# The first block of the first MLP computed by seven products, its early chunks included

## What was changed

`("m0", 0)` joins `FAST`. The input chunks of block 0 now come in the order 0, 4, 1, 5, 2, 6, 3, 7, and the first three of those are the early ones. The down product of the block becomes seven products. The banks of the input chunks change from `WIDE` (0, 1, 4, 5 in turn) to `in_bank`. The weights' load order has a form of its own for this block.

```diff
-FAST = (("m0", 1), ("m0", 2), ("m1", 0), ...
+FAST = (("m0", 0), ("m0", 1), ("m0", 2), ("m1", 0), ...
...
-            if (tag, b - 1) in FAST:
+            if (tag, b) == ("m0", 0):
+                out += ins[:5] + q[:4] + ins[5:6] + q[4:6] + ins[6:] + q[6:] + early
+            elif (tag, b - 1) in FAST:
...
+EARLY_KEYS = [("m0i", FF[j]) for j in range(EARLY)]
...
 def in_bank(tag, blk, c):
 
+    if (tag, blk) == ("m0", 0) and c < EARLY:
+        return EARLY_BANKS[c]
     return c if blk == 0 and c < 2 else 4 + c % 2
+
+
+def splits_at(tag, blk, c):
+
+    if (tag, blk) == ("m0", 0):
+        return c < 3 or c > 5
+    return c > 0 or (tag, blk - 1) in FAST
...
                 elif q == 0 and tag == "m0":
                     e.wait_ge(sem["br_lo"], 8)
+                elif q == 4 and tag == "m0":
                     e.wait_ge(sem["shift"], 4)
...
-                    if before[0] == "m0i" and before[1] < EARLY:
+                    if before in EARLY_KEYS:
                         e.wait_ge(sem["shift"], 1)
...
# TensorE, fast_block
                 for c in range(8):
-                    if blk == 0 and c == 0:
+                    if (tag, blk) == ("m0", 0) and c < EARLY:
+                        early_chunk(c, None if c else lambda: sums_wide(1))
+                        if c == 0:
+                            shift_rows()
+                        elif c == 1:
+                            shift_columns()
+                    elif (tag, blk, c) == ("m0", 0, EARLY):
+                        gemm([job(c)], x, lambda k: ("h2_lo", k + 1))
+                    elif blk == 0 and c == 0:
                         gemm([job(0), job(1)], x, ready, mid, 3)
...
# ScalarE, fast_block
-                    if c or (tag, blk - 1) in FAST:
+                    if splits_at(tag, blk, c):
                         hi()
-                    e.wait_ge(sem["mm"], NO[tag + "i", 8 * blk + FF[c]] + 1)
-                    if blk or k:
-                        e.wait_ge(sem["mlp_lo"], lows + 4 * k - 2)
-                    e.activation(x, ps(in_bank(tag, blk, c)), ACT.Relu).then_inc(sem["mlp_rr"])
+                    if (tag, blk) == ("m0", 0) and c < EARLY:
+                        e.wait_ge(sem["scaled"], c + 1)
+                        e.wait_ge(sem["shift"], 4)
+                        e.activation(x, x, ACT.Relu, bias=NS[:, 1, c:c + 1]).then_inc(sem["mlp_rr"])
+                        if c == 0:
+                            e.wait_ge(sem["mm"], NO[EARLY_KEYS[-1]] + 1)
+                    else:
+                        e.wait_ge(sem["mm"], NO[tag + "i", 8 * blk + FF[c]] + 1)
+                        if blk or k:
+                            e.wait_ge(sem["mlp_lo"], lows + 4 * k - 2)
+                        e.activation(x, ps(in_bank(tag, blk, c)), ACT.Relu).then_inc(sem["mlp_rr"])
...
# VectorE, fast_block
-                    if c or (tag, blk - 1) in FAST:
+                    if (tag, blk) == ("m0", 0) and c < EARLY:
+                        e.wait_ge(sem["h2_lo"], KT)
+                        e.wait_ge(sem["mm"], NO[EARLY_KEYS[c]] + 1)
+                        e.tensor_tensor(TMP[:, c % 2, :], ps(EARLY_BANKS[c]), SQ[:], ALU.mult).then_inc(sem["scaled"])
+                    if splits_at(tag, blk, c):
                         lo()
```

More of the change, by code:

```diff
@@ L41 @@
 SIDE = [("qb", n) for n in range(4)] + [("kb", n) for n in range(4)] + [("ga", n) for n in range(8)]
-FAST = (("m0", 1), ("m0", 2), ("m1", 0), ("m1", 1), ("m1", 2), ("m1", 3), ("m2", 0), ("m2", 1), ("m2", 2), ("m2", 3))
+FAST = (("m0", 0), ("m0", 1), ("m0", 2), ("m1", 0), ("m1", 1), ("m1", 2), ("m1", 3), ("m2", 0), ("m2", 1), ("m2", 2), ("m2", 3))
 FF = (0, 4, 1, 5, 2, 6, 3, 7)
@@ L799, in shift_rows @@
             def shift_rows():
-                e.wait_ge(sem["w_lo"], NO["m0i", EARLY - 1] + 1)
+                e.wait_ge(sem["w_lo"], NO[EARLY_KEYS[-1]] + 1)
                 open_bank(0)
                 for j in range(EARLY):
-                    src = raw(("m0i", j))[0]
+                    src = raw(EARLY_KEYS[j])[0]
                     for k in range(KT):
@@ L821, in early_chunk @@
             def early_chunk(j, mid=None):
-                gemm([(("m0i", j), EARLY_BANKS[j], ("scaled", j + 1))], B, lambda k: ("flo", FOLD["wo"] + k + 1), mid, 6)
+                gemm([(EARLY_KEYS[j], EARLY_BANKS[j], ("scaled", j + 1))], B, lambda k: ("flo", FOLD["wo"] + k + 1), mid, 6)
             def token_norm(tag, norm):
@@ L937, in mlp @@
                         job = ((tag + "i", i), WIDE[c % 4], ("mlp_rr", count(tag, i)))
[L938 to L949, removed]
+                        if i == 0:
                             gemm([job, ((tag + "i", 1), WIDE[1], ("mlp_rr", count(tag, 1)))], x, ready, mid, 3)
@@ L1482, in fast_block @@
                         e.activation(combo("S24", True, k), TMP[:, 3, :], ACT.Copy).then_inc(sem["mlp_hi"])
-                    if blk == 0 and c == 1 and (tag, 3) not in FAST:
+                    if blk == 0 and c == 1 and norm is not None and (tag, 3) not in FAST:
                         sqrt_wide(norm)
@@ L1550, in mlp @@
                         j, b = i % 4, WIDE[(16 * blk + n) % 4]
[L1551 to L1561, removed]
+                        if norm is None:
                             e.wait_ge(sem["mm"], NO[tag + "i", i] + 1)
@@ L2186, in fast_block @@
                         h_lo("S24", k, 4, x3)
-                    if blk == 0 and c == 1:
+                    if blk == 0 and c == 1 and norm is not None:
                         token_mean(tag, norm)
@@ L2209, in fast_block @@
                         y_read(tag, blk, ORDER[s // 2 - 1])
-                    if blk == 0 and s == 4 and (tag, 3) not in FAST:
+                    if blk == 0 and s == 4 and norm is not None and (tag, 3) not in FAST:
                         e.wait_ge(sem["sqrt"], NORM[norm] + 1)
@@ L2269, in mlp @@
                         if norm is None:
[L2270 to L2273, removed]
                             e.wait_ge(sem["mlp_rr"], count(tag, i))
```

## The computation

```python
# first block, MLP "m0"
h2 = modulate(rmsnorm(x, norm2_g[l]), shift2, scale2)     # h * (1 + scale) + shift
y = jnp.square(jax.nn.relu(h2 @ w_mlp_in[l])) @ w_mlp_out[l]
x = x + gate2[:, None, :] * y
```

## Where the time went without the edit

| What | Value |
|---|---|
| time, median of 3 | 1768.66 us (1768.35 to 1769.38) |
| the profiled execution | 1769.15 us, span 1767.3 us, granted clock 1.0 |
| PE busy | 1748.2 us, 99% |
| DVE busy | 1184.8 us, 67% |
| ACT busy | 886.4 us, 50% |
| chain that ended last | PE 99%, DVE 1% |
| load of a chunk into RAW, issue to landing | median 3.3 us |
| PE's waits from 345 to 660 us (blocks 0 to 2 of m0 and most of block 3) | none |

### Profiler output for the unedited kernel

How to read it: one execution, slowest core, us unless ns; L and a number is a source line. 1 busy time by engine, 2 the same in 40 slices (tenths; PEclk the granted TensorE clock), 3 DMA queues, 4 the chain that set the end, 5 groups by cost and what they waited for, 6 DMA issues and landing times.

```text
span 1767.3 us, 21446 instructions
## 1 busy us (share of the span) xinstructions
PE 1748.2 (99%) x8232; PEld 1435.2 (81%) x8232; DVE 1184.8 (67%) x1751; ACT 886.4 (50%) x1373; POOL 19.5 (1%) x47
## 2 busy tenths in 40 slices
PE   6999999999999999999999999999999999999999
PEld 4788788888888888888888888888888888888887
DVE  8487636674667656677567676678846557676767
ACT  5455542452556334467455546365656445454453
POOL 0100000000000000000000000000000000000000
PEclk9999999999999999999999999999999999999999
DMA  8366554234241223311333241412221241424332
GB/s 338 120 194 200 169 168 139 76 108 167 72 155 60 96 84 125 107 56 65 129 118 122 93 155 60 167 48 96 95 96 49 72 167 48 167 92 138 115 109 60
DMA packets 60855, 207.30 MB, mean 117 GB/s; under 512 B 6721, under 2 KB 11073, under 8 KB 60754
## 3 DMA queue, kind: packets, MB, share of 16 engines
q1 hardware_dynamic: 58080, 198.21, 32.6%
q0 software_dynamic: 2384, 7.51, 1.6%
q10 hardware_dynamic: 290, 0.22, 0.0%
HBM read 203.77 MB, written 2.14 MB: 117 GB/s over the span
## 4 chain that ended last, share of the span: by engine, by line
PE 99%; DVE 1%; ACT 0%; DMA 0%; issue 0%; DVEq 0%
PE ps L530 21%; PE ps L532 21%; PE ps L531 21%; PE ps L857 7%; PE ps L856 7%; PE ps L858 7%; PE ps L566 2%; PE ps L568 2%; PE ps L567 2%; PE ps L1131 1%; PE ps L665 1%; PE ps L1017 1%; PE ps L1062 1%; PE ps L746 1%; PE ps L720 0%; PE ps L1048 0%
## 5 line engine op out<-in xcount | busy, mean ns | idle before, releaser
L530 PE MATMUL ps<-R0h,WH 128*128 128x512 f32 x1248 | 492.2, 394 | 3.5 <-DVE R0l L1913 3.5
L532 PE MATMUL ps<-R0h,WL 128*128 128x512 f32 x1248 | 487.1, 390 | 0.0
L531 PE MATMUL ps<-R0l,WH 128*128 128x512 f32 x1248 | 486.9, 390 | 0.0
L1856 DVE TENSOR_TENSOR WL<-RAW,WH 128x1024 fp32r<-128x1024 f32 x278 | 339.3, 1222 | 156.8 <-ACT WH L1263 153.3
L1263 ACT ACTIVATE WH<-RAW 128x1024 fp32r<-128x1024 f32 x278 | 293.1, 1055 | 195.9 <-PE ps L858 98.3
L530 PEld LDWEIGHTS ps<-R0h,WH 128*128 128x128 f32 x1248 | 235.0, 188 | 55.1 <-DVE R0l L1913 3.9
L532 PEld LDWEIGHTS ps<-R0h,WL 128*128 128x128 f32 x1248 | 234.9, 188 | 49.6
L531 PEld LDWEIGHTS ps<-R0l,WH 128*128 128x128 f32 x1248 | 235.1, 188 | 47.8 <-issue 0.2
L1469 ACT ACTIVATE TMP<-ps 128x512 f32<-128x512 f32 x80 | 47.8, 597 | 186.4 <-PE ps L532 186.4
L530 PE MATMUL ps<-R1h,WH 128*128 128x512 f32 x344 | 134.6, 391 | 0.0
L532 PE MATMUL ps<-R1h,WL 128*128 128x512 f32 x344 | 133.9, 389 | 0.0
(11 more groups left out here) (349 smaller groups left out, 2394.9 us busy)
## 6 DMA issues: line engine op xcount, KB each, us to landing
RAW<-in_W SPq DMA_DIRECT2D x308, 512.0 KB, 3.3
ARENA<-in_W SPq DMA_DIRECT2D x52, 512.0 KB, 6.1
CSB<-in_W SPq DMA_DIRECT2D x10, 512.0 KB, 4.2
XT<-in_X SPq DMA_DIRECT2D x4, 512.0 KB, 7.7
ARENA<-bias_scratch POOLq DMA_DIRECT2D x8, 256.0 KB, 4.3
XT<-in_X POOLq DMA_DIRECT2D x8, 256.0 KB, 3.7
out_x<-XT SPq DMA_DIRECT2D x8, 256.0 KB, 2.4
ARENA<-bias_scratch POOLq DMA_DIRECT2D x8, 128.0 KB, 3.7
```

Of the source, the lines that this page charges most:

```text
L530: e.matmul(ps(b), wh, hi, start=first, stop=False)
L531: e.matmul(ps(b), wh, lo, start=False, stop=False)
L532: return e.matmul(ps(b), wl, hi, start=False, stop=last)
L1856: e.tensor_tensor(wl, src, r32(wh), ALU.subtract).then_inc(sem["w_lo"])
```

## Expected

TensorE was taken to set the time, waiting for nothing through m0 before the change. 1768.7 − 5.4 (product) + 9.5 (bank wait) + 2 (clock) = 1774.8 us; predicted 1775.0 us, range 1770.5 to 1778.5.

## On the chip

The edit hardly moved the run time (+0.40%).

| Kernel | Time, median | Ratio to before (95% interval) |
|---|---|---|
| before | 1768.62 us (1768.0 to 1769.38, 6 executions) | 1 |
| changed | 1776.05 us (five executions from 1775.68 to 1776.35) | 1.0040 (1.0029 to 1.0051) |

The change made the kernel 7.4 us slower. One further execution of the changed kernel took 3652.31 us, with TensorE's matmuls starting about 0.44 us apart for the whole run, for which no run here gives the reason, and it is left out of the ratio.

What follows compares the result with a forecast made beforehand.

Steps and rivals of the forecast that it cites:

- the work on the three early chunks: Block 0 of m0, ScalarE: starts at about 375 us after the norm and takes an estimated 13.5 us.
- The saving: Block 0 of m0: one product of 24 matmuls at 0.227 us fewer on TensorE's path, 5.44 us less.
- The wait at the bank: Sixth input chunk, block 0: bank 5 opens at about 389 us where TensorE wanted 379.4, a 9.5 us loss.
- The loads: Fourth chunk's load lands about 3.3 us later, norm slips about 3.5; next weight's load, behind the shift's, counted in 13.5.
- The clock: After 8 us idle, 14 matmuls cost 0.2 us more each: 2.8 us, at two chances in three.
- The sum: Whole kernel: 1768.7 − 5.4 (product) + 9.5 (bank) + 2 (clock) = 1774.8 us.

## Looking back

### Why the prediction was right

It was forecast that the kernel gets slower, to 1775.0 us (range 1770.5 to 1778.5); it took 1776.05 us.

**The main cause.** With seven products in block 0 of m0 the fourth and the sixth input chunk write the same PSUM bank. The relu that empties the bank stands on ScalarE behind all the work on the three early chunks, which can start only after the norm. So TensorE, which had no wait in m0 before, stood idle for 9.1 us ahead of the sixth chunk, and afterwards ran at half clock for 6 us. With two late weight loads put in time and the banks taken in turn as before the change, both vanished and the kernel took 1764.17 us, 11.9 us less than the change. With the loads put in time and the bank clash left in, it took 1769.50 us, so the clash by itself costs 5.3 us.

**The saving is real.** The prediction put it at one product of 24 matmuls at 0.227 us, 5.4 us. The kernel without the new waits is 4.9 us faster than before (0.9974, interval 0.9964 to 0.9984).

**The wait at the bank: right in place, one microsecond small.** The forecast was a bank opened at about 389 us, 9.5 us late. In the trace of the changed kernel the chunk begins at 389.57. Before, it would have begun at 379.5 (the fourth chunk starts at 368.66, plus two chunks of 5.44), and this execution's m0 runs 0.5 us ahead, so it is 10.5 us late: 1.1 us of it from the delays at the fourth and fifth chunks, the rest the wait. The microsecond lies mostly in the work on the three early chunks, for which the prediction estimated 13.5 us: from VectorE's first scaling at 374.70 to the relu that reads the bank, at 388.85, it took 14.2 us. How one reads this off a profile of the kernel before: write down, for the engine that must free the buffer, all that stands in its program between the release of the work (here the norm) and the read, with the durations of the same instructions elsewhere in the trace.

**The loads: right.** The fourth chunk's load had to wait until the matmuls on the raw weights had run, because a fast stretch uses three slots and not four; its split came 3.5 us later, as forecast. The seventh chunk's load stood in the queue behind one that waits for the end of the norm's work; ScalarE waited 3.65 us for it, between the first and the second early relu. The prediction named this load and counted it into its 13.5 us without a size of its own. With both loads in time the same work took 10.9 us (370.42 to 381.33). ScalarE's wait for this load varies from execution to execution: it was 2.33 us in the kernel that differs from the changed one in its banks alone. With the first load alone put right the kernel took 1772.42 us, with both 1769.50 us, against 1776.05.

**The clock: right, and to be counted in full.** The prediction gave two chances in three that an idle time of 8 us brings back the half rate of the kernel's start, and so put 2 us into the sum. In the changed kernel the granted clock fell to 0.50 during the wait, and the next 14 matmuls took 6.1 us (389.57 to 395.68) instead of 3.2: 2.9 us. With 36 idle matmuls in the wait, whose result nobody reads, the clock stayed at 1.00 and the spacing at 0.23 us; the time fell by 1.4 us between medians, a difference that the intervals leave within the noise. In the two traces the part of the run from the sixth chunk on was 2.9 us shorter with them (1382.6 against 1385.5 us), which is the size read from the spacings; the weights had come a microsecond later in that execution, and this took back a part of the gain. The 2 us of the sum were 2.8 us weighted with the chance; the fall itself cost the full size.

The Trainium skill, "TensorE: Matmul & The Clock Gate", in its part on the HAM clock gate, says that this gate has two levels only and that TensorE is at the lower one after idling; and in "Back-to-back issue gap" it gives N/1.2 GHz between starts at the lower one, 426.7 ns for 512 columns. By those, the trace agrees: 0.50 is the only lower level that a stretch without a change of clock shows here, and the starts are 0.43 us apart. For the higher level the page has N/2.4 GHz + 2.5 ns, or 216 ns, for a matmul taken by itself; the trace of this kernel, with a weight load for each matmul, has 227 ns, and that is the figure that the sum uses.

**The sum.** −5.4 for the product, +10.5 for the chunk that comes late, +2.9 for the clock make +8.0 us. Measured were +7.4 between medians, and +8.6 for the one execution whose trace gives the terms.

**Which of them is "the" cause.** None alone. With the banks alone changed the kernel took 1771.08 us, since VectorE, still late on the sums, then made TensorE wait 3.1 us at the first product for the split of its weights. The prediction does not name this second wait; in the changed kernel the one at the bank covers it. With the loads alone it took 1769.50 us, since the bank still cost a wait of 3.5 us and a fall of the clock. Only together do they give 1764.17 us. Taken off the change's 1776.05 us, the two savings are 5.0 and 6.6 us, 11.5 together before rounding; the kernel with both is 11.9 us faster.

### What to carry to other kernels

When a buffer pattern is shared with a stage that runs a backlog, count what stands on the freeing engine between the backlog's start and the read; a two-bank turn that costs nothing in steady state costs the whole backlog here. Taking one wait away can move it to the next place where the same late engine is needed, so look for the next wait before booking the gain. And price a wait of TensorE with its clock: in the profiled executions waits of 3.1, 3.5 and 9.1 us were followed by 13 or 14 matmuls at half rate, which cost 2.7 to 2.9 us, and one of 5.4 us by seven, which cost 1.5 us. The cost did not grow with the wait.

### What the runs showed of the hardware that was not expected

Behind a short wait the clock does not always fall. In the kernel with other banks only, TensorE waited 3.1 us in the profiled execution and its clock fell to 0.50; of ten executions of that same kernel two had a mean granted clock of 1.000 and took 1768.4 us, seven had 0.998 and took 1770.7 to 1773.0 us, and one had 0.999 and took 1769.5 us. Whether the two had the same wait isn't known, since only one execution was profiled. In the kernel with both loads in time, with a wait of 3.5 us, all ten executions had a mean granted clock below 1 (0.998 or 0.999), and took 1769.1 to 1770.3 us.

A granted clock of 1.00 in the profile does not by itself show full rate. In the first microseconds of the kernel before, the profile gives 1.00 while the matmuls start 0.43 us apart, as at half rate (the granted clock is the third number from the end of the first line):

```profile
24.00:28.00 4.00, 4.00 (x10) 3.10 (x10) 4.00 (x6) 1.40 (x3) 0.00 (x0) 1.00 1.03 410
25.50 0.63 PE L531 MATMUL ps<-R0l,WH 128*128 128x512 f32 x1
25.93 0.63 PE L532 MATMUL ps<-R0h,WL 128*128 128x512 f32 x1
```

So the spacing of the starts is to be read beside it.
